# Moving the gate rows of the second block's modulation from the first merge into the second

**Profiler page.** One profiled execution on the slowest core, in us unless ns is written; L12 is line 12 of the kernel. 1 busy time (PEld: TensorE's weight loads), 2 busy tenths in 40 slices (PEclk: granted clock), 3 DMA queues, 4 the chain that ended last, 5 costly groups with the idle time before them and its releaser, 6 DMA issues.

```text
span 1290.4 us, 13779 instructions
## 1 busy us (share of the span) xinstructions
PE 1208.9 (94%) x5120; PEld 711.1 (55%) x5120; DVE 596.2 (46%) x1465; ACT 309.0 (24%) x723; POOL 312.9 (24%) x241
## 2 busy tenths in 40 slices
PE   7999989999999879999999899999999999988885
PEld 3555434454587334688874446776664674433342
DVE  3357384377624783419962367512222543222221
ACT  4203644433321000341032255200011221111110
POOL 7300022355560045073500020311300121211100
PEclk8999999999999889999999899999999989998988
DMA  9959104224246403303240202202249589999995
GB/s 304 218 162 231 66 22 110 82 84 145 66 143 242 153 0 132 131 1 131 86 169 7 66 1 66 71 1 66 66 168 353 210 305 387 410 400 408 413 408 183
DMA packets 95530, 214.97 MB, mean 167 GB/s; under 512 B 20190, under 2 KB 54382, under 8 KB 83640
## 3 DMA queue, kind: packets, MB, share of 16 engines
q1 hardware_dynamic: 81936, 192.61, 41.1%
q0 software_dynamic: 10320, 18.80, 5.9%
q10 hardware_dynamic: 3200, 2.61, 0.6%
HBM read 207.30 MB, written 14.75 MB: 172 GB/s over the span
## 4 chain that ended last, share of the span: by engine, by line
PE 69%; DVE 12%; SPq 9%; DMA 5%; ACT 3%; issue 2%; POOL 0%; POOLq 0%; DVEq 0%; ACTq 0%
PE PS L2531 7%; SPq L3074 7%; PE PS L1044 6%; PE PS L2594 4%; PE PS L1736 4%; PE PS L2702 3%; PE PS L1505 3%; PE PS L3206 3%; PE PS L671 3%; DMA AN<-in_w_down 2%; PE PS L530 2%; PE PS L1970 2%; PE PS L1982 2%; PE PS L1924 2%; PE PS L2278 2%; DVE AN L1342 2%
## 5 line engine op out<-in xcount | busy, mean ns | idle before, releaser
L1044 PE MATMUL PS<-HT,W 128*128 128x512 f32 x256 | 125.2, 613 | 1.7 <-ACT AN L1208 1.7
L1308 POOL TENSOR_SCALAR AN<-AN,SM 128x128 f32<-128x128 f32 (+3 forms) x64 | 72.5, 1140 | 220.6 <-DVE SM L1416 220.6
L1342 DVE SCALAR_TENSOR_TENSOR AN<-AN,COLA 128x256 f32<-128x256 f32 x168 | 93.9, 559 | 6.1 <-DMA AN<-in_w_ada 0.9
L3206 PE MATMUL PS<-AN,HT 128*64 128x512 f32 x192 | 61.6, 632 | 11.5 <-DMA X<-in_w_up 7.3
L2509 POOL TENSOR_TENSOR AN<-W 128x512 f32<-128x512 f32 x8 | 10.2, 1270 | 235.4 <-DMA W<-in_w_in 99.9
L3291 DVE TENSOR_TENSOR HT<-HT,PS 128x256 f32<-128x256 f32 x16 | 6.7, 421 | 130.8 <-ACT HT L3266 130.8
L1044 PEld LDWEIGHTS PS<-HT,W 128*128 128x128 f32 x256 | 44.7, 194 | 39.4 <-issue 36.1
L2702 PE MATMUL PS<-W,AN 128*128 128x512 f32 x128 | 57.1, 595 | 0.0
L1289 ACT ACTIVATE AN<-PS,SM 128x128 f32<-128x128 f32 (+3 forms) x64 | 33.7, 526 | 96.2 <-DVE SM L1395 95.9
L2594 PE MATMUL PS<-AN,W 128*128 128x512 f32 x128 | 55.7, 593 | 0.1
L3266 ACT ACTIVATE HT<-PS 128x256 f32<-128x256 f32 x16 | 6.1, 384 | 184.4 <-PE PS L3206 160.1
(11 more groups left out here) (564 smaller groups left out, 2483.6 us busy)
## 6 DMA issues: line engine op xcount, KB each, us to landing
W<-in_w_in SPq DMA_DIRECT2D x13, 2048.0 KB, 9.0
W<-in_w_down SPq DMA_DIRECT2D x20, 1024.0 KB, 27.0
AN<-in_w_gate SPq DMA_DIRECT2D x17, 1024.0 KB, 25.1
AN<-in_w_up SPq DMA_DIRECT2D x17, 1024.0 KB, 28.4
AN<-in_w_ada SPq DMA_DIRECT2D x16, 1024.0 KB, 5.8
AN<-in_w_down SPq DMA_DIRECT2D x12, 1024.0 KB, 26.1
W<-in_w_in SPq DMA_DIRECT2D x11, 1024.0 KB, 8.0
W<-in_w_gate SPq DMA_DIRECT2D x10, 1024.0 KB, 23.2
```

Of the source, the lines that this page charges most:

```text
L1044: t = pe.matmul(u.ap, w[:, c, tile(m)], hT[:, c, :], start=c == 0, stop=c == 7)
L1308: pool.tensor_scalar(PU[u % 5][:, 0:n], PU[u % 5][:, 0:n], RSUM[:, u:u + 1], None, ALU.mult).then_inc(*sc_pool.up(u))
L1342: dve.scalar_tensor_tensor(out=a, in0=wt[:, c, :], scalar=ca["c2"][:, c:c + 1], in1=a, op0=ALU.mult, op1=ALU.add).then_inc(*ada_dve.up(p, c))
L3206: t = pe.matmul(u.ap[r, :].rearrange("p (n f) -> p n f", n=2), XGT[e % 2][:, c, r], w_gu(3 * e + half)[:, c], start=c == 0, stop=c == 7)
```

**Old kernel.**

- median of 3 runs: 1291.76 us (1286.69 to 1294.51)
- the profiled execution: 1292.25 us, span 1290.4 us, granted TensorE clock 0.968 of full speed
- busy over the span: TensorE 1208.9 us (94%), VectorE 596.2 (46%), ScalarE 309.0 (24%), GpSimd 312.9 (24%)
- chain that ended last, by engine: PE 69%, DVE 12%, SPq 9%, DMA 5%, ACT 3%
- first merge, 403 to 426 us: TensorE busy 16.05 of 23 us, clock 0.94, 279 GB/s
- first merge, 449 to 488 us: TensorE busy 31.56 of 39 us, clock 0.91; VectorE 33.43 us
- second merge, 876 to 914 us: TensorE busy 38.00 of 38 us, clock 1.00; VectorE 9.54, GpSimd 10.18; 56 GB/s
- second merge, 914 to 959 us: TensorE busy 45.00 of 45 us, clock 1.00; VectorE 10.72, GpSimd 6.95; 94 GB/s
- experts, 1046 to 1130 us: TensorE busy 80.72 of 84 us; DMA engines busy 0.99 of the time, 383 GB/s
- experts, 1130 to 1290 us: TensorE busy 123.78 of 160 us; DMA engines busy 0.93, 363 GB/s

**Reference program.**

```python
# first block, its end
m = jax.nn.sigmoid(gate_a) * y_a + jax.nn.sigmoid(gate_b) * y_b     # "first merge"
x = x + m @ w_out

# second block
mod = (c @ w_ada[l] + b_ada[l])[:, None, :]
shift1, scale1, gate1, shift2, scale2, gate2 = jnp.split(mod, 6, axis=-1)
h = rmsnorm(x, norm1_w[l]) * (1.0 + scale1) + shift1
...
merged = jax.nn.sigmoid(g_m) * (hm @ w_br_m[l]) + jax.nn.sigmoid(g_d) * (hd @ w_br_d[l])   # "second merge"
x = x + gate1 * (merged @ w_out[l])
h2 = rmsnorm(x, norm2_w[l]) * (1.0 + scale2) + shift2
x = x + gate2 * hierarchical_moe(h2, ...)
```

**Patch.** Parts 16 to 23 leave the first merge. Their loads, sums and products stand in the second merge, in two rooms (`LATE`) for the weights and three (`LSUM`) for the sums. The products take their turn in the same six banks as the gate products. The sums of the first block's output weights (`OS`) go to other rooms, and GpSimd makes them earlier. The bias rows (`BAR`) are loaded by SyncE in place of ScalarE.

```diff
-    OS = [W[1][:, 2048 * x:2048 * x + 2048].rearrange("p (c n) -> p c n", c=4) for x in range(2)] + [GN]
+    OS = [qrf.rearrange("p (c n) -> p c n", c=4), GS[0], GN]
+    LATE = [AN[:, 6160:8208], AN[:, 8208:10256]]
+    LSUM = [AN[:, 10256 + 256 * n:10512 + 256 * n] for n in range(3)]
...
-        u = B.take(0, 8, "ada", p) if p < EARLY else B.take(6, 7, "ada", p) if p < ATT_PARTS else B.take(6, 8, "ada", p)
+        u = B.take(0, 8, "ada", p) if p < EARLY else B.take(6, 7, "ada", p) if p < ATT_PARTS else B.take(0, 6, "ada", p)
...
@@ sp_merge1
-        for p in range(ATT_PARTS, 24):
-            s = ada_stage(p)
-            if p == ATT_PARTS:
-                ws.wait_ge(*B.use("acc", 3).full)
...
-            else:
-                ws.wait_ge(*ada_dve.at(p - 2, 7))
-            sp.dma_start(STAGE[s].rearrange("p (c n) -> p c n", c=8),
-                         wada[:, :, 256 * PARTS[p]:256 * PARTS[p] + 256]).then_inc(*stage_in[s].up(p))
...
@@ pe_merge1, dve_merge1
-    CHAIN_B, CHAIN_A = {0: 19, 2: 20, 5: 21, 7: 22}, {2: 23}
-    ADA_B, ADA_A = {1: 18, 3: 19, 5: 20}, {0: 21, 2: 22, 5: 23}
...
-        dve_ada(dve, wd, 16, 0, 8)
         dve_gate7(dve, wd, 7)
         dve_gate7(dve, wd, 4)
-        dve_ada(dve, wd, 17, 0, 8)
-        dve_mod(dve, wd, 16)
         dve_gate7(dve, wd, 3)
-        dve_ada(dve, wd, 18, 0, 8)
-        dve_mod(dve, wd, 17)
...
@@ pool_out7
-        wg.wait_ge(*B.use("pb", 3).full)
+        wg.wait_ge(*B.use("acc", 3).full)
         step(("S", 1), pool.tensor_tensor(s1, a21, a22, ALU.add))
+        wg.wait_ge(*B.use("g7", 5, 1).full)
         step(("S", 2), pool.tensor_tensor(s2, s1, a11, ALU.subtract))
         wg.wait_ge(*B.use("g7", 3, 1).full)
         step(("S", 3), pool.tensor_tensor(a21, a11, a21, ALU.subtract))
+        step(("S", 4), pool.tensor_tensor(s4, a12, s2, ALU.subtract))
...
-        step(("S", 4), pool.tensor_tensor(s4, a12, s2, ALU.subtract))
...
@@ sp_merge2
         for part in range(4):
             if part < 2:
                 ws.wait_ge(*B.use(("vd", "om")[part], 3).full)
             else:
                 ws.wait_ge(*B.use("prod", part - 2, 1, 4).full)
...
                 sp.dma_start(w[:, n], wsrc(w2in, g0 + 256 * part, 256)).then_inc(*ring[2 + part % 2].up("g2", part))
+            if part == 2:
+                ws.wait_ge(*B.use("hmT", 3).full)
+                ws.wait_ge(*B.use("hdT", 3).full)
...
+                sp_late(sp, ws, (16, 17))
+        sp_late(sp, ws, (18, 19))
         for n in range(2):
             ws.wait_ge(*B.use("prod", 2 + n, 1, 4).full)
...
             sp.dma_start(wv(2 + n, 8, 512), wsrc(A["w_out_2"][0], 512 * n, 512)).then_inc(*ring[2 + n].up("wo2", n))
+            if n == 0:
+                sp_late(sp, ws, (20, 21, 22, 23))
+
+    def sp_late(sp, ws, parts):
+        for p in parts:
+            if p >= ATT_PARTS + 2:
+                ws.wait_ge(*ada_dve.at(p - 2, 7))
+            sp.dma_start(LATE[p % 2].rearrange("p (c n) -> p c n", c=8),
+                         A["w_ada_2"][0].rearrange("(c p) n -> p c n", p=128)[:, :, 256 * PARTS[p]:256 * PARTS[p] + 256]
+                         ).then_inc(*stage_in[p % 2].up(p))
+
+    LATE_PRODUCTS = {(1, 0): (16, 17), (1, 1): (18,), (2, 0): (19,), (2, 1): (20,), (3, 0): (21, 22), (3, 1): (23,)}
+    LATE_SUMS = {(1, 0): (18,), (1, 1): (19,), (2, 0): (20,), (2, 1): (21, 22), (3, 0): (23,)}
+
+    def pe_late(pe, wp, g, n):
+        for p in LATE_PRODUCTS.get((g, n), ()):
+            pe_ada(pe, wp, p)
+
+    def dve_late(dve, wd, g, n):
+        for p in LATE_PRODUCTS.get((g, n), ()):
+            dve_mod(dve, wd, p)
+        for p in LATE_SUMS.get((g, n), ()):
+            dve_ada(dve, wd, p, 0, 8)
...
@@ pe_merge2
             pe_gate_pair(pe, wp, g, 0)
+            pe_late(pe, wp, g, 0)
             pe_gate_pair(pe, wp, g, 1)
+            pe_late(pe, wp, g, 1)
...
@@ dve_merge2
                 dve_gate_first(dve, wd, g, 0)
                 dve_gate_pair(dve, wd, g, 0)
+                dve_late(dve, wd, g, 0)
             dve_gate_first(dve, wd, g, 1)
             if g:
                 gated(g, 0)
             dve_gate_pair(dve, wd, g, 1)
+            if g:
+                dve_late(dve, wd, g, 1)
             if g == 0:
                 dve_turn_hm(dve, wd)
                 gated(g, 0)
+                dve_ada(dve, wd, 16, 0, 8)
             gated(g, 1)
+            if g == 0:
+                dve_ada(dve, wd, 17, 0, 8)
```

More of the change, by code:

```diff
@@ L307, in build @@
     ACC = [MISC[:, 56:312], MISC[:, 312:568]]
-    BAR = AN[:, PBo + 1024:PBo + 2048]
     STAGE = [glf, SQ, QR.rearrange("p i d -> p (i d)"), B2.rearrange("p h k -> p (h k)")]
+    LATE = [AN[:, 6160:8208], AN[:, 8208:10256]]
+    LSUM = [AN[:, 10256 + 256 * n:10512 + 256 * n] for n in range(3)]
+    BAR = AN[:, 11024:12048]
     w1in, w2in = A["w_in"], A["w_in_2"][0]
@@ L1315, in ada_sum @@
             return EACC[:, 256 * (p % 4):256 * (p % 4) + 256]
-        return ACC[p % 2] if p < ATT_PARTS else (ACC + [TY[:, 0:256]])[(p - ATT_PARTS + 2) % 3]
+        return ACC[p % 2] if p < ATT_PARTS else LSUM[p % 3]
     def dve_ada(dve, wd, p, lo, hi):
@@ L1321, in dve_ada @@
         s = ada_stage(p)
-        wt = EADA[p % 2] if p < EARLY else STAGE[s].rearrange("p (c n) -> p c n", c=8)
+        wt = EADA[p % 2] if p < EARLY else (LATE[s] if p >= ATT_PARTS else STAGE[s]).rearrange("p (c n) -> p c n", c=8)
         for c in range(lo, hi):
@@ L1334, in dve_ada @@
                     wd.wait_ge(*av_pe.at(12))
-                elif p == ATT_PARTS:
-                    wd.wait_ge(*B.use("acc", 3).full)
+                elif ATT_PARTS <= p < ATT_PARTS + 3:
+                    wd.wait_ge(*B.use("hdT", 3).full)
                 else:
@@ L1351, in ada_stage @@
     def ada_stage(p):
-        return 0 if p < ATT_PARTS else 2 + p % 2
+        return 0 if p < ATT_PARTS else p % 2
     def dve_mod(dve, wd, p):
@@ L1437, in sp_merge1 @@
             sp.dma_start(wv(2 + half, 8, 512), wsrc(w1in, 3864 + 512 * half, 512)).then_inc(*ring[2 + half].up("gb", half))
-        for p in range(ATT_PARTS, 24):
-            s = ada_stage(p)
-            if p == ATT_PARTS:
-                ws.wait_ge(*B.use("acc", 3).full)
[L1442 to L1446, removed]
-            else:
-                ws.wait_ge(*ada_dve.at(p - 2, 7))
-            sp.dma_start(STAGE[s].rearrange("p (c n) -> p c n", c=8),
-                         wada[:, :, 256 * PARTS[p]:256 * PARTS[p] + 256]).then_inc(*stage_in[s].up(p))
[L1451 to L1455, removed]
+        ws.wait_ge(*gate7_pool.at("S", 4))
+        ws.wait_ge(*B.use("g7", 2, 1).full)
+        sp.dma_start(wv(2, 8, 512), wsrc(A["w_out"], 0, 512)).then_inc(*ring[2].up("wo", 0))
+        ws.wait_ge(*B.use("g7", 4, 1).full)
+        sp.dma_start(wv(3, 8, 512), wsrc(A["w_out"], 512, 512)).then_inc(*ring[3].up("wo", 1))
+        for i in range(NT):
+            sp.dma_start(xs[:, i, :], A["x"][0, tile(i), :]).then_inc(*x_again[i].up())
     def pool_gate7(pool, wg):
@@ L1518, in pe_merge1 @@
                 pe_gate7(pe, wp, x, pair)
-            if x in (6, 4, 3):
-                pe_ada(pe, wp, {6: 15, 4: 16, 3: 17}[x])
+            if x == 6:
+                pe_ada(pe, wp, ATT_PARTS - 1)
         for n, m in enumerate(ORDER_B):
@@ L1528, in pe_merge1 @@
             t.then_inc(*u.filled)
-            if n in ADA_B:
-                pe_ada(pe, wp, ADA_B[n])
         for m in range(8):
@@ L1538, in pe_merge1 @@
             t.then_inc(*u.filled)
-            if m in ADA_A:
-                pe_ada(pe, wp, ADA_A[m])
     def act_merge1(act, wa):
[L1543 to L1546, removed]
         def gate(a, b, pair):
@@ L1623, in dve_merge1 @@
             dve.tensor_tensor(MT1[:, m, :], u.ap, MT1[:, m, :], ALU.mult).then_inc(*u.read)
[L1624 to L1627, removed]
         for m in range(8):
@@ L1637, in dve_merge1 @@
             dve.tensor_tensor(MT1[:, m, :], MT1[:, m, :], g, ALU.add).then_inc(*mt_dve.up("m", m))
[L1638 to L1641, removed]
         for kx, nm in ((1, "n1"), (3, "n2")):
-            wd.wait_ge(*B.use("ada", 23).out)
+            wd.wait_ge(*B.use("ada", ATT_PARTS - 1).out)
             dve.tensor_scalar(MODC[:, kx, :], MODC[:, kx, :], 1.0, None, ALU.add).then_inc(*mod_dve.up("one", kx))
@@ L2468, in sp_merge2 @@
                 sp.dma_start(w[:, n], wsrc(w2in, g0 + 256 * part, 256)).then_inc(*ring[2 + part % 2].up("g2", part))
+            if part == 2:
+                ws.wait_ge(*B.use("hmT", 3).full)
+                ws.wait_ge(*B.use("hdT", 3).full)
+                for n, kind in enumerate((2, 5)):
+                    sp.dma_start(BAR[32 * n:32 * n + 1, :], A["b_ada_2"][:, kind * 1024:(kind + 1) * 1024]).then_inc(*bars_in.up())
+                sp_late(sp, ws, (16, 17))
+        sp_late(sp, ws, (18, 19))
         for n in range(2):
```

**Forecast.** The prediction took TensorE to bound both merges. From 1291.8 us it took 19 us gained in the first merge and added 48 us lost in the second: about 1321 us, predicted as 1320, range 1303 to 1334.

**Outcome.** Slower: a run takes 2.2% more time than it did.

The changed kernel takes 1323.34 us (median of 4 runs, 1311.87 to 1325.48) where the kernel before took 1293.13 us in the four runs beside it (1286.69 to 1299.66): a ratio of 1.0215, with a 95% interval of 1.0137 to 1.0294. It is slower by about 30 us. The profiled execution is the one of 1325.48 us; its span is 1323.6 us.

A forecast was written before the change was run, and what follows sets the result against it.

The forecast's parts named there:

- Late loads stop TensorE twice in the second merge: Second merge: loads of parts 18 and 20, issued behind 2 MB of other weights, make TensorE wait 20 us twice.
- TensorE's order: Second merge: after the last gate product of pass (1,1), TensorE's next instruction is part 18's product; part 20 likewise after (2,1).
- The gain in the first merge: First merge: waits for these rows' sums and slower matmuls after them go, about 17 us, and perhaps 2 us more of latency.
- 2 us of latency: First merge: perhaps 2 us more of latency removed, beyond about 17 us of waits and slower matmuls.
- The loss in the second merge: Second merge: 20 us of waits twice, some 4 us for sums 21 and 22, about 4 us of slower matmuls: 48 us.
- Each late load: Second merge, parts 18 and 20: about 12.5 us to landing, 4.5 us sum and bias, about 3 us gate work: 20 us.
- The two sums of parts 21 and 22 ahead of the gating: Second merge, VectorE: sums 21 and 22 stand ahead of the gating, some 4 us more.
- Slower matmuls: Second merge, TensorE: matmuls run slower after the stalls, about 4 us.
- The other side: Second merge: late loads land before TensorE needs them, only the first merge's gain stays, 1273 us; faster by over 1%: 0.04.

**Why the prediction was right.**

The prediction was 1320 us (1303 to 1334) and slower by over 1%; measured were 1323.34 us and a ratio of 1.0215 (1.0137 to 1.0294). Late loads stop TensorE twice in the second merge, as it said. That the total came so close is in part luck, because errors in its terms nearly cancel.

The main cause is the place of two loads in SyncE's order. Part 18's 1 MB of modulation weights is issued only after the last gate product of pass (1,1), behind 2 MB of gate weights, and part 20's after that of pass (2,1), behind 2 MB of output weights. VectorE's sum of each part stands in VectorE's order ahead of the gate work and the gating that free TensorE's banks. So VectorE stops until the load has landed, and TensorE stops with it: 36.9 us in two waits, of 18.7 and 18.2 us. With these loads (and three more) ahead of the wait for the gate product, and nothing else changed, both waits were gone and the kernel took 1290.0 us in place of 1323.3. What the 2 MB ahead cost was not run alone; in the changed kernel both loads landed 10.7 us after their issue, and part 23's, with nothing ahead of it, after 5.2 us.

The prediction also pointed at TensorE's order, in which the next instruction is the product of just the late part. That is not what costs. With the products of parts 18 and 20 one pass later (and that of part 22 too), and the loads and sums left in place, TensorE waited 41.5 us in front of the branch products instead, and the kernel took 1326.64 us. Nor is it the added work: with the loads early and three sums behind the gating, all eight parts fit into the second merge without a wait, and the kernel took 1274.21 us.

**The gain in the first merge, forecast as 19 us.** The forecast was 17 us of waits and slower matmuls and 2 us of latency, and it left the eight products out on both sides. TensorE reached the output product of the first block 20.5 us earlier (467.5 against 488.0 us). Of this 3.5 us are the eight products that moved, so the 17 us came out and the 2 us did not.

Outside the second merge (taken from its first branch product to the first output product behind it) the span fell by 18.9 us, from 1162.9 to 1144.0. That this is the forecast figure is luck: two differences that the forecast did not see nearly cancel. The lead of 20.5 us was only 13.9 us at the second merge's first branch product (817.0 against 830.9 us). Work that the change does not touch lost 6.6 us there: TensorE was busy about 5 us longer with it, and idle under 2 us longer. Behind the second merge the changed kernel then gained 5.0 us (327.0 us to the end in place of 332.0). There the granted clock was 0.81 from 1023.4 to 1060 us in the kernel before, and 0.95 at the same place in the changed kernel, from 1061.6 to 1098 us; that this makes the 5.0 us was not tested.

The window view of the changed kernel shows part of the lost lead, 656 to 664 us (stretch, length, busy us and count of PE, PEld, DVE, ACT and POOL, granted clock, DMA share, GB/s):

```profile
656.00:664.00 8.00, 8.00 (x14) 3.84 (x15) 1.28 (x4) 0.84 (x2) 0.00 (x0) 0.54 0.19 77
```

TensorE was busy throughout, and the clock was at 0.54 on average, mostly the 1.2 GHz level. In the 8 us before, TensorE had been busy for 7.43 us, with one wait of 0.57 us. The same 16 matmuls take 9.32 us there (L1938 in the chain) and 6.87 us in the kernel before (L1970 at 676.65 us). Five more traces of kernels with the freed first merge have a lead of 15.4, 19.9, 15.5, 16.8 and 16.2 us at the first branch product, where theirs at the output product was 20.6, 16.8, 24.0, 22.0 and 19.5 us. So where such slow stretches fall differs between executions, and in one of the five the lead grew. Why a stretch with a busy TensorE is given the lower clock was not settled.

**The loss in the second merge, forecast as 48 us.** From the first branch product to the output product the time grew from 127.5 to 179.6 us, by 52.1 us, or 48.6 without the eight products. Its terms:

- Each late load was put at 12.5 us to landing, 4.5 us for the sum and 3 us for the gate work ahead of the bank's release. The trace has about 12 us from TensorE's stop at 863.3 us to the sum at 875.05, 4.4 us of sum and bias, and 2.5 us from there to the release at 881.9: 18.7 us, and 18.2 us at the second place (923 to 941 us). The forecast of 20 us each was slightly high.
- The two sums of parts 21 and 22 ahead of the gating were put at 4 us. The wait there is 3.2 us, of which 2.2 us stand on VectorE's side as a wait for part 21's load.
- Slower matmuls were put at 4 us. They cost 8.4 us: TensorE is busy for 139.4 us of this stretch, and for 131.0 us in the kernel with five loads earlier and the sums behind the gating, which has the same matmuls. At the second place two groups of 16 take 9.44 and 10.02 us where the pace of the kernel before gives 6.87 each, 5.7 us in all; at the first place 32 take 14.81 us in place of 13.73; and the two late products right behind the long waits take 1.22 us each in place of 0.43. This is the term that was sized too low, by half.

Together this is 36.9 + 3.2 + 8.4 = 48.5 us. The sum of 48 us was met because the waits were put 3.9 us too high and the slower matmuls 4.4 us too low.

The windows show the clock that belongs to the slower matmuls (changed kernel, inside the first wait and at its end):

```profile
862.00:870.00 8.00, 1.26 (x6) 0.76 (x4) 0.00 (x0) 0.00 (x0) 5.05 (x4) 0.88 0.73 228
870.00:878.00 8.00, 0.00 (x0) 0.00 (x0) 2.77 (x6) 0.00 (x0) 0.00 (x0) 0.50 0.94 298
878.00:884.00 6.00, 2.06 (x4) 1.37 (x5) 5.72 (x16) 0.91 (x2) 0.00 (x0) 0.50 0.00 0
```

TensorE idles from 863.3 us; by 870 us the granted clock is at 0.50, the 1.2 GHz level, and it still is there when the work begins again. The Trainium skill says so too ("TensorE: Matmul & The Clock Gate", section "Part 1: The HAM clock gate (the "warmup" mystery)"): an idle TensorE is clocked at 1.2 GHz. The trace agrees, at 0.50 in these two windows.

**The other side, 1273 us, if the late loads land in time.** The prediction gave this little chance, and it did not happen: part 18's load was issued 1.0 us after TensorE had come to a stop. As a measure of what the idea could give it was nearly exact: with five loads issued earlier and VectorE's sums of the second passes (parts 19, 21 and 22) behind the gating, the kernel took 1274.21 us, a ratio of 0.9845 (0.9815 to 0.9876).

**What the forecast for the early loads got wrong.** With only the five loads moved, 1276 us was expected and 1290.0 measured. A second wait was there, mostly hidden behind the long ones: VectorE's order. In the last pass of group 2, two sums stand ahead of the gating that frees TensorE's bank. With the loads early, TensorE waited 6.3 us there and 1.7 us behind one sum in group 1. Putting the three sums behind the gating removed both waits and shortened the stretch from 141.7 to 131.0 us.

The Trainium skill ("DMA: Bandwidth & Descriptors", section "Rules for kernel authors") has the rule that this case turns on: issue the DMA early, compute, and wait for it late. Moving the five loads earlier agrees with it: 1290.0 us in place of 1323.3.

**What to carry to other kernels.**

When work is moved into a stretch where one engine is full and the others have room, the free time of the others is not enough. Follow each moved load from its place in the issuing queue: what it waits for, how many bytes stand ahead of it there, and what the full engine does next when that wait ends. Then do the same with every in-order engine between: a sum that stands ahead of the step that frees a bank holds the full engine, even when nobody needs the sum yet. Here this was the part that decided: moving only the products later gained nothing (1326.64 us against 1323.34).

If a moved piece costs more than expected, look for a second wait behind the first. Here the long waits hid most of one that came from VectorE's order (3.2 us in the change, 8.3 us in all with the loads early).

**What the runs showed of the hardware that was not expected.**

A small store goes with a slow large load. In the changed kernel GpSimd writes 8 KB of modulation columns to memory, with a pattern of single elements of 4 bytes, while part 21's 1 MB comes in. That load landed 21.1 us after its issue. The summary lines of the DMA view, 924 to 932 us and then 934 to 944 us (busy tenths and GB/s in 40 slices, packets):

```profile
DMA packets 1789, 2.84 MB, mean 355 GB/s; under 512 B 16, under 2 KB 789, under 8 KB 1789
```

```profile
DMA packets 814, 0.78 MB, mean 78 GB/s; under 512 B 64, under 2 KB 814, under 8 KB 814
```

```profile
scr_mod<-SM POOLq DMA_DIRECT2D x1, 8.0 KB, 15.0
```

The rate fell from 355 to 78 GB/s while the store, issued at 928.9 us and 15.0 us long, was under way. At the first place part 19's load stood in the same order, second behind 2 MB of other weights, with no store beside it, and landed 11.9 us after its issue. In the other kernels with late parts the load that met the store landed after 21.7 us (only parts 18 and 19 earlier), 22.1 us (products later), 15.9 us (five loads earlier) and 10.5 us (the sums behind the gating too). In the last two it was part 23's load, which in the changed kernel came when the store was over and landed after 5.2 us. That the store is the reason is inferred from this; no kernel with only the store left out was run.

GpSimd and VectorE hold each other up. In the kernel with five loads issued earlier, the seven chained steps of one sum take 6.33 us in place of 3.61 us. VectorE's and GpSimd's timelines of that kernel:

```profile
863.49 6.33 DVE L1344 SCALAR_TENSOR_TENSOR AN<-AN,COLA 128x256 f32<-128x256 f32 x7
```

```profile
863.38 1.26 POOL L2508 TENSOR_TENSOR AN<-AN,W 128x512 f32<-128x512 f32 x1
864.73 1.33 POOL L2509 TENSOR_TENSOR W<-W 128x512 f32<-128x512 f32 x1
866.13 1.33 POOL L2510 TENSOR_TENSOR AN<-W,AN 128x512 f32<-128x512 f32 x1
```

Single steps in the chain take 1.38 us in this time, about the length of one GpSimd step, and 0.50 us once GpSimd is done. GpSimd loses less: L2509 and L2510 take 1.33 us each here, and 1.26 us in the changed kernel at 866 us, where VectorE stands still. The Trainium skill ("SBUF — State Buffer", section "Who interferes with whom") says that a VectorE instruction with two SBUF inputs contends with a GpSimd instruction that reads SBUF. The sum's step has two inputs in SBUF, and the trace agrees.
